# A decoder trunk of two layers: the order of the stretch ahead of the attention jobs is rearranged

## The diff under test

The stick scores, their suffix sums and the flips take turns in four banks (4 to 7) where scores and sums had two. On TensorE all four stick scores follow `latent_up` at once, then the first half of chunk 7, the hidden product and its turn, four flips (layer 0), the second half of chunk 7, four more flips, and the compression's output. VectorE sums the squares of both latent tiles, reads the four scores, and only then works on the latent heads; ScalarE does the stick chain (absolute value, exponential, logarithm) ahead of the copy of the hidden product. The squares of the two latent tiles lie in separate parts of `tmp`. The load of chunk 7 goes ahead of the second compression weight; the slots of later chunks are permuted, and the slots of the compression weights are refilled when `c1` is done. Two semaphores are replaced by the counters of the banks.

```diff
 def bank_uses():
-    banks = {..., "wide": (2, 3, 4, 5)}
+    banks = {..., "wide": (2, 3, 4, 5), "stick": (4, 5, 6, 7)}
...
-        use("proj", [(L, "c1"), (L, "c1t")] + [(L, "proj", 7, t) for t in range(NT)] + [(L, "c2")])
+        use("proj", [(L, "proj", 7, 0), (L, "c1"), (L, "c1t"), (L, "proj", 7, 1), (L, "c2")])
...
-        use("score", [(L, "z", h) for h in range(4)] + [(L, "S", h) for h in range(4)])
+        use("stick", [(L, "z", h) for h in range(4)])
+        if L == 0:
+            use("stick", [(L, "flip", h) for h in range(8)])
+        use("stick", [(L, "S", h) for h in range(4)])
...
 def weight_chunks():
-        seq += [(L, "in", c) for c in range(SPLIT_CHUNKS)] + [(L, "small"), (L, "w1", 0), (L, "w1", 1)]
-        slots += [0, 1, 2, 0, 1, 2, 0] + [1, 2, 3]
+        seq += [(L, "in", c) for c in range(SPLIT_CHUNKS)] + [(L, "small"), (L, "w1", 0), (L, "in", 7), (L, "w1", 1)]
+        slots += [0, 1, 2, 0, 1, 2, 0] + [1, 2, 0, 3]
...
                 elif kind in ("small", "w1"):
-                    bank_written(sp, (L, "c2"))
+                    bank_written(sp, (L, "c2" if kind == "small" else "c1"))
...
# ScalarE
-                    act_e.wait_ge(*((head_sums, NT * L + NT) if t == 0 else (mla_sums, NT * L + 1)))
-                    act(tmp[:, 0:768], mqk[:, t, :, :]..., ACT.Square).then_inc(mla_sq, 1)
+                    act_e.wait_ge(head_sums, NT * L + NT)
+                    act(tmp[:, 768 * t:768 * t + 768], mqk[:, t, :, :]..., ACT.Square).then_inc(mla_sq, 1)
+                act_e.wait_ge(stick_z, L + 1)
+                act_e.wait_ge(mla_sums, NT * L + NT)
+                link(act(stick_tmp[:, :, :], stick, ACT.Abs))
+                link(act(tmp, tmp, ACT.Exp, scale=-1.0))
+                act(tmp, tmp, ACT.Ln, bias=1.0).then_inc(stick_ln, 1)
+                projection_out(L, 7, 0)
                 key = (L, "c1")
                 read_out(key, c1_rows, ps[0:64 + CMP_ROWS, bank(key), 0:256])
...
                 act(ce[:, :, :], ch[:, :, :], ACT.Exp, scale=-1.0).then_inc(ch_exp, 1)
-                projection_out(L, 7, 0)
-
-                act_e.wait_ge(stick_z, L + 1)
-                act_e.wait_ge(mla_sums, NT * L + NT)
-                link(act(stick_tmp[:, :, :], stick, ACT.Abs))
-                link(act(tmp, tmp, ACT.Exp, scale=-1.0))
-                act(tmp, tmp, ACT.Ln, bias=1.0).then_inc(stick_ln, 1)
...
# VectorE
                 for t in range(NT):
-                    latent_heads(L, t)
+                    latent_sums(L, t)
...
-                stick_scores(0)
-                stick_scores(1)
+                for h in range(4):
                     key = (L, "z", h)
                     bank_written(dve, key)
                     V.scalar_tensor_tensor(out=stick[:, h, :], in0=ps[:, bank(key), 0:384], ...)
...
+                dve.sem_inc(stick_z, 1)
+                for t in range(NT):
+                    latent_heads(L, t)
+                dve.wait_ge(stick_ln, L + 1)
+                V.scalar_tensor_tensor(out=stick_tmp[:, :, :], ...).then_inc(stick_sp, 1)
...
+                bias_out_of(range(4))                  # copies of four flips, layer 0
                 dve.wait_ge(ch_exp, L + 1)
...
-                stick_scores(2)
-                stick_scores(3)
...
                 V.tensor_reduce(ksum[0:N_CMP, :], csq[0:N_CMP, :, :], AX.X, ALU.add).then_inc(ck_sums, 1)
+                bias_out_of(range(4, 8))
                 dve.wait_ge(ck_rstd, L + 1)
...
# TensorE
-                compress_hidden(L)
...
                 for h in range(4):
-                    if h == 2:
-                        compress_turn(L)
                     key = (L, "z", h)
...
-                for t in range(NT):
-                    project(L, 7, t)
+                project(L, 7, 0)
+                compress_hidden(L)
+                compress_turn(L)
+                if L == 0:
+                    pe.wait_ge(bias_in, 16)
+                flip_bias(range(4))
+                project(L, 7, 1)
+                flip_bias(range(4, 8))
                 compress_out(L)
...
-                if L == 0:
-                    pe.wait_ge(bias_in, 16)
-                    for h in range(8):
-                        key = (0, "flip", h)
-                        bank_taken_over(pe, key)
-                        done(mm(ps[:, bank(key), 0:384], flip[:, :], bias[:, h, :], start=True, stop=True), key)
```

More of the change, by code:

```diff
@@ L61, in bank_uses @@
 def bank_uses():
-    banks = {"turn": (0, 1), "proj": (2, 3), "score": (4, 5), "outp": (6, 7), "wide": (2, 3, 4, 5)}
+    banks = {"turn": (0, 1), "proj": (2, 3), "score": (4, 5), "outp": (6, 7), "wide": (2, 3, 4, 5), "stick": (4, 5, 6, 7)}
     turns, count, plan = {kind: 0 for kind in banks}, [0] * 8, {}
@@ L86, in bank_uses @@
         use("proj", [(L, w, t) for t in range(NT) for w in ("uq", "ukv")])
-        use("proj", [(L, "c1"), (L, "c1t")] + [(L, "proj", 7, t) for t in range(NT)] + [(L, "c2")])
+        use("proj", [(L, "proj", 7, 0), (L, "c1"), (L, "c1t"), (L, "proj", 7, 1), (L, "c2")])
         use("proj", [(L, "proj", *LATE_GATES[s]) for s in sorted(LATE_GATES)])
         use("proj", [(L, "y", t, h, m) for t in range(NT) for h in range(2) for m in range(3)])
-        use("score", [(L, "z", h) for h in range(4)] + [(L, "S", h) for h in range(4)])
+        use("stick", [(L, "z", h) for h in range(4)])
+        if L == 0:
+            use("stick", [(L, "flip", h) for h in range(8)])
+        use("stick", [(L, "S", h) for h in range(4)])
         use("score", [(L, "sc", i) for i in range(NT)] + [(L, "s", j, half) for j in range(len(JOBS)) for half in range(2)])
         use("wide", [(L, "out", t, h) for t in range(NT) for h in range(2)])
-        if L == 0:
-            use("outp", [(L, "flip", h) for h in range(8)])
         use("outp", [(L, "sbo", hp) for hp in range(2)] + [(L, "mlao", i, 0) for i in range(NT)])
@@ L104, in weight_chunks @@
     for L in range(DEPTH):
-        seq += [(L, "in", c) for c in range(SPLIT_CHUNKS)] + [(L, "small"), (L, "w1", 0), (L, "w1", 1)]
-        slots += [0, 1, 2, 0, 1, 2, 0] + [1, 2, 3]
-        seq += [(L, "in", c) for c in range(SPLIT_CHUNKS, 11)] + [(L, "wo", 0), (L, "wo", 1), (L, "wout", 0), (L, "wout", 1)]
-        slots += [0, 1, 2, 3] + [0, 1, 2, 3]
+        seq += [(L, "in", c) for c in range(SPLIT_CHUNKS)] + [(L, "small"), (L, "w1", 0), (L, "in", 7), (L, "w1", 1)]
+        slots += [0, 1, 2, 0, 1, 2, 0] + [1, 2, 0, 3]
+        seq += [(L, "in", c) for c in range(8, 11)] + [(L, "wo", 0), (L, "wo", 1), (L, "wout", 0), (L, "wout", 1)]
+        slots += [2, 3, 1] + [0, 2, 3, 1]
         if L == 0:
             seq += [(L, kind, g) for kind, g in DENSE_CHUNKS]
-            slots += [m % RING for m in range(len(DENSE_CHUNKS))]
+            slots += [(0, 2, 3, 1)[m % RING] for m in range(len(DENSE_CHUNKS))]
     assert len(seq) == len(slots)
@@ L311, in trunk @@
         ng_exp = sem("ng_exp")
-        stick_out = sem("stick_out")
         vexp_ready = sem("vexp_ready")
@@ L318, in trunk @@
         cmp_s, cmp_e, cmp_p = sem("cmp_s"), sem("cmp_e"), sem("cmp_p")
-        max_ready, exp_ready, probs_ready, pv_done = sem("max_ready"), sem("exp_ready"), sem("probs_ready"), sem("pv_done")
+        max_ready, exp_ready, probs_ready = sem("max_ready"), sem("exp_ready"), sem("probs_ready")
         gates_ready, merged, x_mixed = sem("gates_ready"), sem("merged"), sem("x_mixed")
@@ L340, in bank, with out_key @@
             return uses[key][0]
+        def out_key(L, j):
+            kind, i, r = JOBS[j]
+            return (L, "mlao" if kind == "mla" else "nsao", i, r)
         def bank_taken_over(pe, key):
@@ L710, in mixers @@
                     act_e.wait_ge(mla_rope_in, L + 1)
-                    act_e.wait_ge(*((head_sums, NT * L + NT) if t == 0 else (mla_sums, NT * L + 1)))
-                    act(tmp[:, 0:768], mqk[:, t, :, :].rearrange("p h d -> p (h d)"), ACT.Square).then_inc(mla_sq, 1)
+                    act_e.wait_ge(head_sums, NT * L + NT)
+                    act(tmp[:, 768 * t:768 * t + 768], mqk[:, t, :, :].rearrange("p h d -> p (h d)"), ACT.Square).then_inc(mla_sq, 1)
+                act_e.wait_ge(stick_z, L + 1)
[4 more added lines that the diff above has]
+                projection_out(L, 7, 0)
                 key = (L, "c1")
@@ L739, in mixers @@
                     key = (L, "sbo", hp)
-                    act_e.wait_ge(stick_out, 2 * L + hp + 1)
-                    nc.scalar.copy(yT[:, hp, :], ps[:, bank(key), 0:SEQ]).then_inc(bank_free[bank(key)], 1)
+                    read_out(key, yT[:, hp, :], ps[:, bank(key), 0:SEQ])
                 for s in range(STEPS):
@@ L807, in job_turned @@
                 n = len(JOBS) * L + j
-                if n >= 2:
-                    act_e.wait_ge(pv_done, n - 1)
+                if j >= 2:
+                    bank_written(act_e, out_key(L, j - 2))
                 w = 2 * (i + 1) * P
@@ L816, in job_out @@
                 kind, i, r = JOBS[j]
```

(64 more changed lines are left out.)

## What the kernel has to compute

```
for layer in range(2):
    h = rmsnorm(x, mix_norm[layer])                  # x: 256 x 1024, float32
    proj = h @ w_in[layer]                           # all mixer inputs, and the gate logits
    y_sb  = stick_breaking_attention(...) @ sb_w_o   # 4 heads of 64
    y_nsa = native_sparse_attention(...) @ nsa_w_o   # 8 heads in 2 groups
    y_mla = multi_head_latent_attention(...) @ mla_w_o  # 4 heads, q and k of 96
    g = sigmoid(gate_logits + b_gate[layer])
    x = x + (g0 * y_sb + g1 * y_nsa + g2 * y_mla) @ w_out[layer]
    h = rmsnorm(x, ffn_norm[layer])
    x = x + (swiglu(h) if layer == 0 else moe_swiglu(h))   # 8 experts, top 2

# stick-breaking: z = q k^T / 8, causal k < q
log_stay = where(causal, log_sigmoid(-z), 0)
after = reverse cumsum(log_stay) - log_stay
w = where(causal, exp(log_sigmoid(z) + after), 0);  out = w @ v

# compression (sparse attention): blocks of 32 tokens, stride 16
c = silu(flat_blocks @ w1) @ w2        # w1: 2048 x 256, for k and for v; k is then normed

# latent heads: rmsnorm(q), rmsnorm(k) over 96, then rope on the last 32
```

## Baseline

| | |
|---|---|
| median of 3 runs | 1815.57 us (1814.43 to 1820.3) |
| profiled execution | 1816.47 us, span 1814.8 us |
| TensorE (PE) busy | 1734.8 us, 96% |
| VectorE (DVE) busy | 1283.2 us, 71% |
| ScalarE (ACT) busy | 1005.3 us, 55% |
| GpSimd (POOL) busy | 37.7 us, 2% |
| chain that ended last | PE 85%, DVE 6%, issue 4%, ACT 3%, POOL 1%, DMA 1% |
| the stretch, layer 0 | 108.6 us (end of `latent_up`) to 162.8 us (first job) |
| the stretch, layer 1 | 585.3 us to 630.4 us |

### One profiled run, no edit

How to read it: one execution, slowest core, us unless ns; L and a number is a source line. 1 busy time by engine, 2 the same in 40 slices (tenths; PEclk the granted TensorE clock), 3 DMA queues, 4 the chain that set the end, 5 groups by cost and what they waited for, 6 DMA issues and landing times.

```text
span 1814.8 us, 19233 instructions
## 1 busy us (share of the span) xinstructions
PE 1734.8 (96%) x7924; PEld 1335.9 (74%) x7924; DVE 1283.2 (71%) x1149; ACT 1005.3 (55%) x932; POOL 37.7 (2%) x68
## 2 busy tenths in 40 slices
PE   7989999999898999899999999999999999999996
PEld 5755557888786555678778788788788788787885
DVE  5544555544545544678888888888888888888885
ACT  3414434443434244367667677677677676676773
POOL 1110000000002000000000000000000000000000
PEclk9989999999899999899999999999999999999999
DMA  8525326553354341869999899899899899899990
GB/s 278 172 93 185 94 95 230 186 186 116 140 179 145 141 128 69 316 231 360 344 331 364 324 345 365 314 357 368 302 365 367 309 362 368 300 365 335 338 351 25
DMA packets 202599, 464.63 MB, mean 256 GB/s; under 512 B 6766, under 2 KB 20692, under 8 KB 202505
## 3 DMA queue, kind: packets, MB, share of 16 engines
q1 hardware_dynamic: 201348, 461.71, 70.8%
q10 hardware_dynamic: 1156, 1.61, 0.3%
HBM read 462.24 MB, written 1.06 MB: 255 GB/s over the span
## 4 chain that ended last, share of the span: by engine, by line
PE 85%; DVE 6%; issue 4%; ACT 3%; POOL 1%; DMA 1%; DVEq 0%; SPq 0%; ACTq 0%
PE ps L1898 56%; PE ps L1532 6%; PE ps L1560 5%; PE ps L1829 3%; PE ps L1567 2%; ACT w_hi L862 2%; PE ps L2003 2%; PE ps L1911 2%; PE ps L1847 1%; PE ps L1971 1%; PE ps L1667 1%; PE ps L1653 1%; PE ps L1700 1%; DVE hT L1331 1%; DMA arena<-in_w_in_dram 1%
## 5 line engine op out<-in xcount | busy, mean ns | idle before, releaser
L1349 DVE TENSOR_TENSOR w_lo<-arena,w_hi 128x2048 fp32r<-128x2048 f32 (+1 forms) x345 | 781.2, 2274 | 197.8 <-ACT w_hi L862 197.5
L862 ACT CAST w_hi<-arena 128x2048 fp32r<-128x2048 f32 (+1 forms) x345 | 654.0, 1896 | 257.2 <-PE ps L1898 257.1
L1898 PE MATMUL ps<-w_hi,e_hi 128*128 128x512 f32 x896 | 359.6, 401 | 1.5 <-DVE e_lo L1428 1.5
L1898 PE MATMUL ps<-w_hi,e_lo 128*128 128x512 f32 x896 | 351.1, 392 | 0.0
L1898 PE MATMUL ps<-w_lo,e_hi 128*128 128x512 f32 x896 | 241.4, 391 | 0.0
L1898 PEld LDWEIGHTS ps<-w_hi,e_hi 128*128 128x128 f32 x896 | 168.4, 188 | 38.1 <-issue 3.3
L1898 PEld LDWEIGHTS ps<-w_lo,e_hi 128*128 128x128 f32 x896 | 168.2, 188 | 37.4
L1898 PEld LDWEIGHTS ps<-w_hi,e_lo 128*128 128x128 f32 x896 | 168.4, 188 | 37.1 <-issue 1.7
L1898 PE MATMUL ps<-w_hi,a_hi 128*128 128x512 f32 x536 | 168.2, 395 | 3.9 <-DVE a_lo L1323 3.9
L1898 PE MATMUL ps<-w_hi,a_lo 128*128 128x512 f32 x536 | 166.7, 392 | 0.0
L1898 PE MATMUL ps<-w_lo,a_hi 128*128 128x512 f32 x536 | 142.9, 391 | 0.0
(11 more groups left out here) (316 smaller groups left out, 1901.5 us busy)
## 6 DMA issues: line engine op xcount, KB each, us to landing
arena<-in_moe_w_gate_dram SPq DMA_DIRECT2D x56, 2048.0 KB, 10.3
arena<-in_moe_w_up_dram SPq DMA_DIRECT2D x56, 2048.0 KB, 10.1
arena<-in_moe_w_down_dram SPq DMA_DIRECT2D x56, 2048.0 KB, 9.5
arena<-in_w_in_dram SPq DMA_DIRECT2D x20, 2048.0 KB, 9.5
arena<-in_dense_w_gate_dram SPq DMA_DIRECT2D x5, 2048.0 KB, 7.9
arena<-in_dense_w_up_dram SPq DMA_DIRECT2D x5, 2048.0 KB, 7.9
arena<-in_dense_w_down_dram SPq DMA_DIRECT2D x5, 2048.0 KB, 7.6
arena<-in_nsa_cmp_w_dram SPq DMA_DIRECT2D x4, 2048.0 KB, 8.4
```

The source lines that it names most:

```text
L862: nc.scalar.copy(w_hi[q % SPLIT_BUFS][:, 0:w], src[:, w * half:w * half + w]).then_inc(hi_ready, 1)
L1349: V.tensor_tensor(w_lo[q % SPLIT_BUFS][:, 0:w], src[:, w * half:w * half + w], w_hi[q % SPLIT_BUFS][:, 0:w].bitcast(F32), ALU.subtract).th ...
L1898: ins = mm(out_, lhs, rhs, start=(opening and k == 0 and n == 0), stop=(closing and k == rows - 1 and n == len(which) - 1))
```

## Measured

New time over old: 0.9897, so faster.

| | before | changed |
|---|---|---|
| median | 1815.86 us (4 runs) | 1797.45 us (1796.05 to 1801.29, 4 runs) |
| ratio, 95% interval | | 0.9897 (0.9883 to 0.9911) |
| profiled execution / its span | 1816.47 / 1814.8 us | 1796.05 / 1794.2 us |
| TensorE busy | 1734.8 us | 1726.3 us |
| stretch in layer 0 | 54.2 us | 41.7 us |

What follows compares the result with a forecast made beforehand. The prediction took TensorE as the bound, except where it waits. About 10 us in layer 0 and 8 in layer 1 (18 to 19, of which a low clock may take back 1 to 2) gave 1797.5 us, between 1792.5 and 1802.

Steps and rivals of the forecast that it cites:

- Idle time: TensorE's waits before the attention jobs vanish: 1.5 + 5.0 us in layer 0, 2.3 + 2.5 us in layer 1.
- a new wait on the stick exponentials: In layer 0, TensorE waits about 1.2 us for the stick exponentials, which the flips covered before.
- four rows: Full clock returns 2.5 us (eighth chunk), 1.7 (suffix sums) in layer 0; 1.7 (hidden product), 1.7 (eighth chunk) in layer 1.
- A low clock that moves into the new order: The low clock merely moves into the new order and may take back 1 to 2 us of 18 to 19.
- Weights earlier: The second compression weight has 9 us more to land; weights of what follows are asked for earlier.
- The way to slower: Late stick logarithm holds back hidden-product copies; TensorE idles at low clock; 13 us more a layer, 1824 us; slower 0.02.

## Review

### Why the prediction was right, and which term it left out

The main cause: TensorE no longer waits in the stretch ahead of the attention jobs, and with the waits the low clock went. Over both layers its idle time in the stretch fell from 15.2 to 4.4 us, and the busy time of the same products fell by 10.7 us. About 8.2 us of that is the clock, which rose from 0.87 and 0.92 to 1.00; the rest are products that run closer together at the same clock. The time fell from 1815.86 to 1797.45 us, where 1797.5 had been forecast.

**Idle time.** The forecast took away waits of 1.53 and 4.97 us in layer 0, 2.27 and 2.55 us in layer 1, added about 1.2 for a new wait on the stick exponentials and so came to 5.9 and 4.8 us; the stretches lost 6.1 and 4.7. The new wait is 0.64 us. Two more that it did not name came in: TensorE waits 0.47 us in each layer for the copy of the hidden product, and in layer 0 it waits 0.89 us for the compressed keys, as VectorE now copies four flips (1.86 us) while their root is taken. Short waits that it had not counted, such as 0.61 us ahead of the first job, went away and made up for them.

**Clock.** The forecast gave 7.6 us for four rows, and these gave 7.5: the product of the eighth chunk behind the wait (9.56 to 7.13 us in layer 0, 8.81 to 7.13 in layer 1), layer 1's hidden product (8.85 to 7.16) and the suffix sums of layer 0 (5.27 to 3.61). It left out the third and fourth score of layer 0, right behind the wait: they took 2.05 us at a granted clock of 0.50, and 1.31 us where unread products kept the clock full, so 0.7 us more. The Trainium skill (TensorE: Matmul & The Clock Gate, What's actually happening) says of this clock: "the default state is throttled, and activity releases the throttle". This case agrees: with nothing but unread products put into the waits of the kernel before, the stretches ran at 1.00 instead of 0.87 and 0.92 and were 6.2 us shorter with 11 us more of products in them.

One of the four rows came right without its reason being shown. The suffix sums stand 20 us behind the long waits, in a row of short products with waits of at most 0.56 us. With only the latent heads moved, the wait of 4.97 us was gone and they still took 5.27 us; with unread products in the waits and the same neighbours they took 3.65. What lowers their clock is open.

**Products closer together.** The forecast put this at nothing, and it is the term that it left out: 2.2 to 2.5 us. With unread products and the full clock, the real products of the two stretches took 40.7 and 34.9 us; in the changed kernel they take 39.26 and 34.21. The four scores take 1.6 us in one piece in each layer, where two and two took 0.9 and 1.3. The eight flips take 5.3 us in two groups, where they took 6.0 in one, at the full clock both times; that two banks held them up by short waits, where they have four now, is likely but was not tested alone.

**What took back some of it.** A low clock that moves into the new order was given 1 to 2 us, which the forecast of 1797.5 us hardly takes off its sum of 18 us. In the stretch it did not come, since every stage there is at 1.00. But from the first job of layer 1 to the end the trace shows 1186.5 us against 1184.4, with the same products in the same order. Of these 2.1 us, 1.5 lie in the last 23 us, where TensorE's clock fell around waits of 2.15 and 1.40 us in the trace of after and not in that of before. It is hardly a cost of the faster stretch: every other trace, two of them of kernels with 1813 and 1816 us, has this low clock, and takes 22.8 to 24.9 us from there to the end against 21.85. The one trace of before is the exception; why is open. The hit on the total to 0.1 us is luck: the stretches gave about 3 us more than the sum, and the medians differ by 3 us less than the stretches of the two traces.

**Weights earlier.** The forecast said that the second compression weight gets 9 us more to land, and took chunk 7 for landed. The first holds: issued at 100.97 us and landed 8.1 us later, it is needed at 116.8 instead of 108.6. The second is the part that it passed over lightly. With chunk 7's load put back behind that weight it is issued 9 us later and lands 13.3 us after its issue instead of 7.8, TensorE waits 5.19 and 5.81 us, and the kernel takes 1813.06 us: about four fifths of the gain are gone.

**The way to slower.** It was a late logarithm on ScalarE, which holds the copy of the hidden product behind it. The mechanism exists, but has slack: the copies ahead end at 119.8 us, and the product is done near 124. With the latent heads put ahead of the scores again it is used up: the copy waits, TensorE idles 4.15 us in each layer, the flips behind take 5.17 us against 2.76, and the kernel takes 1811.62 us. That is about 7 us a layer, where 13 had been put on it.

**Parts.** They don't add up. The latent heads behind the scores, alone in the old kernel, gave 11.3 us (1805.76 beside 1817.05). Yet in the new kernel undoing the load order, the latent heads or the four banks each leaves only 4 to 6.4 us of the gain. The four banks alone and the earlier load alone were not tried in the old kernel. With the scores in two banks it takes 1811.38 us, for TensorE waits 2.93 us a layer and the chunk behind runs in part at the low clock (8.48 and 8.83 us). The new order puts scores, chunk and hidden product back to back, and each of the three parts keeps one of them ready. Each of the three cost more than had been expected of it.

### What to carry to other kernels

Price a wait of TensorE with the rows behind it: here 10.7 us of idle time brought back about 8 more in clock, and the short products right behind a wait count too. A lower busy time is not all clock, though: set it beside a kernel that has the full clock in the same place. When products are moved forward, list what each then needs (weights, a bank, the reader of the bank, the copy on a queue with a fixed order) and check the time of each, for one that is late costs most of the gain. Look for the cheapest reordering first: one engine's order alone gave 11 of the 19 us.

### What the runs showed of the hardware

Two 2 MB loads issued 0.4 us apart on one queue do not share evenly: the first landed after 8.3 us, close to the 8.1 us that it takes when the other has been issued 7 us ahead of it, the second after 13.3 us against 7.4 to 7.8 when nothing is under way. So here the second of the two was late, and the first hardly slowed.

Of the waits ahead of a long product, 1.39, 1.53 and 1.71 us left the clock at its full level, 2.4 GHz (7.16 us for the hidden product behind them). 2.93, 4.15 and 5.19 us were followed by products at 1.2 GHz for part of their time, and so was one of 2.27 us (8.85 us for the same hidden product). The length of the wait alone does not tell: near the end of the kernel, around the same waits of 2.15 and 1.40 us, the clock stayed full in one trace and fell to half in seven, and the same suffix sums behind the same waits of at most 0.56 us took 3.65 us in one trace and 5.27 in another.
